# Six more seven-product pairs inside the attention steps, with the weights' sums made by DMAs

### Which function is being tuned?

```python
for l in range(2):
    h = rms_norm(x, pre_norm_g[l])
    proj = h @ w_in[l]                       # [512, 1024] @ [1024, N_IN]
    (a_val, a_glu, a_gate, b_q, b_f, b_i, b_gate,
     c_xbc, c_dt, c_z, d_cq, d_ckv, d_kr, d_gate) = split(proj)
    y_a = conformer_conv_branch(...)         # 31 taps, layer norm, 256x256 product
    y_b = hgrn2_branch(...)                  # gated linear recurrence
    y_c = ssd_branch(...)                    # 4-tap convolution, state space
    y_d = mla_branch(...)                    # 4 heads of latent attention
    y = concatenate([y_a, y_b, y_c, y_d]) @ w_out[l]
    x = x + rms_norm(y, post_norm_g[l])
```

### What was edited?

Tiles 10 to 21 become six more pairs of seven products: one or two products stand at each place where a half stood. ScalarE copies every product (eight copies of 128x256 a pair) where it copied a tile of 128x512. VectorE adds the products up at six places inside the attention (`mix_added`) and makes the four sums of the inputs ahead of the layer's first gate; the gates of branch b and some taps come earlier. VectorE's sums of the weights (`weight_sum`, `out_weight`) go: for all 22 pairs of both layers GpSimd issues DMAs, some of them accumulating, that write the sums to a scratch tensor in DRAM, a pair at a time, from the first Gelu of the network on; SyncE loads three full slots and a half one for each pair. The clearing of the tile BS stands behind all these DMAs. The small matmuls with ones for the norms write 64 rows each, and ScalarE reads them in twice as many instructions. Signs of some sums are turned and the rows of the output weights are ordered anew.

```diff
+MIXED = (10, 12, 14, 16, 18, 20)
 LATE = (22, 24, 26)
-LATE_DST = {22: 26, 24: 24, 26: 22}
-LATE_ORDER = (0, 1, 2, 3, 5, 4, 6)
-OUT_ORDER = [(0, 0), (0, 3), (1, 0), (0, 1), (0, 2), (0, 4), (0, 5), (0, 6), (1, 3), (1, 1), (1, 2), (1, 4), (1, 5), (1, 6)]
+LATE_DST = {10: 2, 12: 4, 14: 10, 16: 12, 18: 14, 20: 20, 22: 26, 24: 24, 26: 22}
+PAIRS = MIXED + LATE + (NPROJ, NPROJ + 2)
+PRODUCTS = (0, 1, 2, 3, 5, 4, 6)
+USE = {j: PRODUCTS for j in PAIRS}
+USE[NPROJ] = (0, 3, 4, 5, 2, 1, 6)
+MIXES = [(j, x) for j in MIXED for x in PRODUCTS]
+MIX_PLACES = [2, 2, 1, 2, 2, 2, 2, 1, 2, 2, 2, 1] * 2
+MIX_PLACES = [MIXES[sum(MIX_PLACES[:p]):sum(MIX_PLACES[:p + 1])] for p in range(len(MIX_PLACES))]
+NADDED = len(MIXED) + 8
+OUT_ORDER = [(g, x) for g in range(2) for x in USE[NPROJ + 2 * g]]
+
+
+def place_of(j, x):
+
+    return divmod(USE[j].index(x), 2)
+
+
...
-        LATE_W = {22: (PJ2[:, 22, :], PJ2[:, 23, :], PJ2[:, 19, :]), 24: (CA[:, 0, :], CA[:, 1, :], PJ2[:, 16, :]),
-                  26: (PJ2[:, 19, :], R[:, 0:SEQ], POSF[:, :])}
         LATE_GT = {j: GT[0 if j == 24 else 1] for j in LATE}
+        LATE_GT |= {j: PJ2[:, 22 - 2 * (y % 2):24 - 2 * (y % 2), :] for y, j in enumerate(MIXED)}
+        LATE_GT[20] = PJ2[:, 16:20:3, :]
+        GATE_GT = {20: GT[0], 22: GT[1], 24: GT[0], 26: GT[0]}
...
+        def load_source(l, j, y):
+
+            slot_ = a["wst"][LAYER0 + (NPROJ + KD) * l + j]
+            if j not in PAIRS or USE[j][2 * y:2 * y + 2] == (0, 1):
+                return slot_
+            if y == 3:
+                return weight_blocks(l, j)[3]
+            return a["wsum"][l, PAIRS.index(j), y]
+
...
+                for k, (j, y) in enumerate(LOADS):
+                    if (j, y) == (PAIRS[0], 1):
+                        sp.wait_ge(SEMS["w_sums"], 16 * (NSUMS // LAYERS) * (l + 1))
+                    load(LAYER0 + NLOADS * l + k, load_source(l, j, y))
+                    if (j, y) == (4, 0):
...
-                def half(i):
-
-                    part(10 + i // 2, 4 * (i % 2), 4 * (i % 2) + 4)
+                def mix(p):
+
+                    for j, x in MIX_PLACES[p]:
+                        late(j, x)
 
                 def late(j, *products):
 
-                    r0, r1 = j % WSLOTS, (j + 1) % WSLOTS
-                    s1, s2, s4 = LATE_W[j]
-                    a11, a12, s3, a22 = ring[:, r0, 0:512], ring[:, r0, 512:1024], ring[:, r1, 0:512], ring[:, r1, 512:1024]
-                    left = (a11, a12, s2, s1, s4, s3, a22)
                     right = (HN[:, 0:4, HF[0]], HN[:, 4:8, HF[0]], SIDE[:, 1], SIDE[:, 0], HN[:, 4:8, HF[1]], SIDE[:, 2], SIDE[:, 3])
                     for x in products:
                         b = late_bank(l, j, x)
-                        if x == 0:
-                            slot(r0)
-                        if x == 2:
-                            slot(r1)
-                            pe.wait_ge(*n("sa_ready", 2 if j == 22 else 1))
-                        if x == 5:
+                        y, z = place_of(j, x)
+                        if z == 0:
+                            slot(ring_at(l, j, y))
+                        if (j, x) == (PAIRS[0], 2):
                             pe.wait_ge(*n("sa_ready"))
                         take(b)
                         for k in range(4):
-                            ins = mm(bank(b)[:, 0:256], left[x][:, k * P:k * P + P], right[x][:, k, :],
+                            ins = mm(bank(b)[:, 0:256], pair_block(l, j, x)[:, k * P:k * P + P], right[x][:, k, :],
                                      start=(k == 0), stop=(k == 3))
-                            if k == 0 and x == 0:
-                                freed(ins, (j - 1) % WSLOTS)
-                            if k == 0 and x == 6:
-                                freed(ins, r0)
+                            if k == 0 and z == 0:
+                                freed(ins, (ring_at(l, j, y) - 1) % WSLOTS)
                         ins.then_inc(SEMS[f"ba{b}"], 1)
 
                 def d_sums():
                     pe.wait_ge(*n("d_tok"))
                     take(2)
-                    for b in range(2):
-                        ins = mm(bank(2), c("ones"), SQD[:, b, :], start=(b == 0), stop=(b == 1))
-                    ins.then_inc(SEMS["ba2"], 1)
-                    take(3)
-                    mm(bank(3), c("ones"), SQD[:, 2, :], start=True, stop=True).then_inc(SEMS["ba3"], 1)
+                    half_ones = c("ones", 0, 64)
+                    mm(bank(2)[0:64], half_ones, SQD[:, 0, :], start=True, stop=False)
+                    mm(bank(2)[64:128], half_ones, SQD[:, 2, :], start=True, stop=True)
+                    mm(bank(2)[0:64], half_ones, SQD[:, 1, :], start=False, stop=True).then_inc(SEMS["ba2"], 1)
 
...
+                    low, high = slice(0, 64), slice(64, 128)
+                    take(4)
+                    take(5)
+                    for rows, cc, b, o in ((low, 0, 4, low), (high, 0, 5, high), (low, 1, 4, high), (high, 1, 5, low)):
+                        ins = mm(bank(b)[o], c("ones")[rows, 0:64], SQB[rows, cc, :], start=True, stop=True)
+                        if cc:
+                            ins.then_inc(SEMS[f"ba{b}"], 1)
 
...
                     d_score(h, 2)
-                    half(6 * h)
+                    mix(6 * h)
...
-                full(3)
-                released(af(RD[:, 1, :], bank(3), ACT.Ln, bias=epsc[:, 0:1], scale=1.0 / P), 3)
+                for x, width in ((0, 256), (1, P)):
+                    for rows in (slice(0, 64), slice(64, 128)):
+                        ins = af(RD[rows, x, :], bank(2)[64 * x:64 * x + 64], ACT.Ln, bias=epsc[rows, 0:1], scale=1.0 / width)
+                released(ins, 2)
                 step(act.drain())
                 af(RD[:, :, :], RD[:, :, :], ACT.Exp, scale=-0.5).then_inc(SEMS["d_root"], 1)
...
+                    mix(6 * h)
                     d_exps(2)
                     if h == 3:
                         b_rect(5)
                     d_turned(0)
+                    mix(6 * h + 1)
                     d_exps(3)
-                    evac(10 + 3 * h, (2, 5, 12, 15)[h])
-                    if h == 1:
-                        mark("b_tok")
-                    if h >= 2:
-                        mark("c_in")
                     d_turned(1)
+                    mix(6 * h + 2)
...
+            pool.wait_ge(SEMS["o_norm"], 1)
+            pool.dma_start(PAR2[:, :, :], a["par2"]).then_inc(SEMS["par2_in"], 16)
+            pool.dma_start(SW[:, :], a["small"][0]).then_inc(SEMS["small_in"], 16)
+            pool.wait_ge(SEMS["ffg"], 1)
+            pairs = [(l, j) for l in range(LAYERS) for j in PAIRS]
+            sums = [0]
+
+            def sum_step(l, j, x, src, **how):
+                pool.dma_start(sum_block(l, j, x), src, **how).then_inc(SEMS["w_sums"], 16)
+                sums[0] += 1
+
+            def sums_landed():
+                pool.wait_ge(SEMS["w_sums"], 16 * sums[0])
+
+            for l, j in pairs:
+                a11, a12, a21, a22 = weight_blocks(l, j)
+                for x, src in ((3, a21), (2, a11), (5, a21), (4, a12)):
+                    sum_step(l, j, x, src)
+                sums_landed()
+                sum_step(l, j, 3, a22, accum_op=ALU.add)
+                sum_step(l, j, 5, a11, accum_op=ALU.add)
+                sums_landed()
+                sum_step(l, j, 2, sum_block(l, j, 3), accum_op=ALU.add)
+                sums_landed()
+                sum_step(l, j, 4, sum_block(l, j, 2), accum_op=ALU.add)
+                if place_of(j, 1) != (0, 1):
+                    sum_step(l, j, 0, a11)
+                    sum_step(l, j, 1, a12)
+                sums_landed()
+            assert sums[0] == NSUMS
 
             for l in range(LAYERS):
                 if l == 0:
-                    pool.wait_ge(SEMS["o_norm"], 1)
-                    pool.dma_start(PAR2[:, :, :], a["par2"]).then_inc(SEMS["par2_in"], 16)
-                    pool.dma_start(SW[:, :], a["small"][0]).then_inc(SEMS["small_in"], 16)
                     nc.gpsimd.memset(BS[:, :, :, :], 0.0).then_inc(SEMS["b_zero"], 1)
                     pool.wait_ge(SEMS["b_zero"], 1)
...
-                def weight_sum(j, x):
-                    r0, r1 = j % WSLOTS, (j + 1) % WSLOTS
-                    s1, s2, s4 = LATE_W[j]
-                    a11, a12, s3, a22 = ring[:, r0, 0:512], ring[:, r0, 512:1024], ring[:, r1, 0:512], ring[:, r1, 512:1024]
-                    if x == 0:
-                        for k in (j, j + 1):
-                            k += LAYER0 + (NPROJ + KD) * l
-                            dve.wait_ge(SEMS[f"w_ready{k % WSLOTS}"], 16 * (k // WSLOTS + 1))
-                        link(tt(s1, s3, a22, ALU.add))
-                        link(tt(s2, s1, a11, ALU.subtract))
-                    else:
-                        link(tt(s3, a11, s3, ALU.subtract))
-                        link(tt(s4, a12, s2, ALU.subtract))
-                    post("sa_ready")
 
...
```

(189 more changed lines are left out.)

119 lines of the change are left out of this document (41 added, 78 removed).

### What did one profiled run look like?

How to read it: one execution, slowest core, us unless ns; L and a number is a source line. 1 busy time by engine, 2 the same in 40 slices (tenths; PEclk the granted TensorE clock), 3 DMA queues, 4 the chain that set the end, 5 groups by cost and what they waited for, 6 DMA issues and landing times.

```text
span 1481.8 us, 19050 instructions
## 1 busy us (share of the span) xinstructions
PE 1459.8 (99%) x7324; PEld 1106.2 (75%) x7324; DVE 963.4 (65%) x1709; ACT 456.2 (31%) x950; POOL 43.6 (3%) x40
## 2 busy tenths in 40 slices
PE   9999999999999999999999999999999999999997
PEld 6886777888888888888888854555878845556875
DVE  6849477623778666777634257778784476877864
ACT  3674544430121111111100142233543342243442
POOL 0252000000000000000000000000000000000000
PEclk9999999999999999999999999999999999999999
DMA  5211111142113222222222232112132312111132
GB/s 218 86 43 58 57 58 58 58 162 86 71 58 115 85 86 86 85 86 86 85 86 95 73 118 71 43 58 72 44 127 87 115 57 71 43 58 43 58 123 77
DMA packets 38297, 120.10 MB, mean 81 GB/s; under 512 B 4000, under 2 KB 8352, under 8 KB 37696
## 3 DMA queue, kind: packets, MB, share of 16 engines
q1 hardware_dynamic: 37872, 116.66, 22.5%
q0 software_dynamic: 336, 2.23, 0.4%
HBM read 112.58 MB, written 6.29 MB: 80 GB/s over the span
## 4 chain that ended last, share of the span: by engine, by line
PE 91%; DVE 6%; DVEq 1%; issue 1%; ACT 1%; DMA 0%; SPq 0%; ACTq 0%
PE PS L865 21%; PE PS L962 16%; PE PS L932 9%; PE PS L685 5%; PE PS L536 5%; PE PS L1234 4%; PE PS L809 4%; PE PS L1411 3%; PE PS L990 3%; PE PS L1387 3%; PE PS L525 2%; PE PS L641 2%; PE PS L1033 1%; PE PS L1081 1%; PE PS L1049 1%; PE PS L779 1%
## 5 line engine op out<-in xcount | busy, mean ns | idle before, releaser
L962 PE MATMUL PS<-HN,ring 128*128 128x512 f32 x576 | 258.0, 595 | 0.0
L962 PEld LDWEIGHTS PS<-HN,ring 128*128 128x128 f32 x576 | 107.1, 190 | 120.9 <-issue 118.6
L865 PE MATMUL PS<-SC 128*128 128x257 f32 x624 | 144.0, 380 | 1.7 <-DVEq L2221 1.6
L1746 ACT ACTIVATE SC<-PS 128x257 f32<-128x257 f32 x60 | 23.1, 384 | 371.4 <-PE PS L865 292.3
L865 PEld LDWEIGHTS PS<-SC 128*128 128x128 f32 x624 | 118.2, 190 | 19.5 <-DVEq L2221 2.5
L2857 DVE SCALAR_TENSOR_TENSOR SC<-SC 128x512 f32<-128x512 f32 x120 | 90.1, 751 | 6.0 <-DVE SC L2840 1.0
L865 PE MATMUL PS<-HN,ring 128*128 128x257 f32 x352 | 79.8, 380 | 0.0
L865 PEld LDWEIGHTS PS<-HN,ring 128*128 128x128 f32 x352 | 66.8, 190 | 9.5
L536 PE MATMUL PS<-HN,ring 128*128 128x257 f32 (+1 forms) x320 | 71.6, 383 | 0.0
L536 PEld LDWEIGHTS PS<-HN,ring 128*128 128x128 f32 x320 | 60.4, 190 | 10.1 <-issue 1.0
L1234 PE MATMUL PS<-HN,ring 128*128 128x256 f32 x256 | 56.4, 380 | 0.0
(11 more groups left out here) (582 smaller groups left out, 2657.0 us busy)
## 6 DMA issues: line engine op xcount, KB each, us to landing
ring<-wst SPq DMA_DIRECT2D x188, 512.0 KB, 3.3
outT<-X SPq DMA_DIRECT2D x18, 256.0 KB, 4.4
X<-xT SPq DMA_DIRECT2D x16, 264.0 KB, 5.7
X<-outT SPq DMA_DIRECT2D x16, 256.0 KB, 5.0
V<-small POOLq DMA_DIRECT2D x2, 1024.0 KB, 7.1
outT<-X SPq DMA_DIRECT2D x4, 384.0 KB, 2.6
V<-s5w SPq DMA_DIRECT2D x1, 1280.0 KB, 10.5
consts<-cst SPq DMA_DIRECT2D x1, 1236.0 KB, 13.1
```

The source lines that it names most:

```text
L865: ins = mm(PS[at % 8 // 2][:, at % 2, 0:257], left[:, b * P:b * P + P], right[:, b, :], start=(b == 0), stop=(b == 3))
L962: ins = mm(bank(b), ring[:, r, i * P:i * P + P], HN[:, i, 0:SEQ], start=(i == 0), stop=(i == KD - 1))
```

### How fast was the old version?

| | |
|---|---|
| time, median of 3 runs | 1485.22 us (1484.84 to 1485.47) |
| profiled execution | 1483.91 us, span 1481.8 us |
| granted TensorE clock, mean | 0.999 |
| PE busy | 1459.8 us (99%), 7324 matmuls |
| DVE / ACT / POOL busy | 963.4 / 456.2 / 43.6 us |
| the first layer of the second block | about 880 to 1200 us of the span |
| first Gelu of the first block's network (L1739 ACT) | starts at 446.9 us |
| DVE first use of the cleared tile (L2908) | piece of the chain at 961.12 us |
| L1804 ACT, copy of 128x512 out of PSUM | 597 ns each |
| L1739 ACT Gelu, 22 of them | 446.9 to 693.9 us |

### What was expected?

TensorE was taken to bound the kernel in the second block. Gains of 10.5, about 2 and 4 us, 16 us in sum, less 6 us of waiting made it 10 us faster: 1475 us, between 1464 and 1493 us.

### What happened to the run time?

Change in run time: +3.0%.

The kernel after took 1531.59 us (median of 4 runs, 1521.69 to 1534.98), the kernel before 1485.35 us in the same series: a ratio of 1.030 (95% interval 1.027 to 1.034). It is 3% slower, outside the range given, and at the time (about 1533 us) that the prediction named for the case that the clearing comes late. The runs after are 13 us apart, those before 0.7 us.

The account below looks back on a forecast made before the run.

Parts of the forecast that it names:

- the case that the clearing comes late: At 26 us a pair GpSimd's DMAs end near 1019 us, clearing BS 58 us late; kernel about 1533 us; slower: chance 0.19.
- TensorE would win about 10 us net: Second block: 16 us gained from matmuls and idle time, less 6 us of new waiting in the attention.
- the clearing would come in time: GpSimd's DMAs for 22 pairs, from 447 us, would finish before VectorE wants BS near 961 us.
- its price for a pair of sums: On GpSimd's queue: four landings in a row at about 5 us each, 20 us a pair.
- the time at which the tile is wanted: VectorE would want BS near 961 us, which allows 23.4 us a pair.
- the slow outcome: The kernel after would be slower than before, most likely through the late clearing of BS; chance 0.19.
- The net gain: Over the whole kernel: 16 us gained less 6 us given back, 10 us faster; faster: chance 0.75.
- the work taken from TensorE: Twelve pairs as seven products: 7.0 us down to 6.1 us each, 0.87 us a pair, 10.5 us in all.
- what is given back: Attention steps pass through busier VectorE and ScalarE, so TensorE waits some 3 us more per layer, 6 us.

### Why was the prediction wrong?

**The main cause.** The clearing of one tile (BS, 1.8 us of GpSimd's time) was put behind 22 pairs of weight sums' DMAs in GpSimd's list. It ran at 997.57 us, VectorE had been waiting for it for 64.5 us, and TensorE then stood for 60.4 us. With the clearing alone moved back ahead of the DMAs the kernel took 1472.7 us against 1531.6 us: the place of this instruction cost 58.9 us (57.9 us when each time is set against the kernel before in its own series, 1484.3 and 1485.4 us). With the clearing in time the change makes the kernel 0.8% faster (ratio 0.9919, interval 0.9905 to 0.9934).

**Which step failed.** The forecast of 1475 us rested on two parts: TensorE would win about 10 us net, and the clearing would come in time. The second failed, by its price for a pair of sums and by the time at which the tile is wanted. The mechanism was seen, with the right number of rounds in a row. A round was priced at about 5 us, 20 us a pair, which ends the row near 887 us, from one load of 1024 KB that landed in 5.4 us; the other such load of the kernel before landed in 8.7 us, beside busier DMA engines. Measured were 25.0 us a pair. The first pair's four rounds took 6.5, 7.7, 4.1 and 5.7 us (from 447.86 to 454.40, 462.05, 466.19 and 471.92). The means over 22 pairs were 7.6, 7.5, 4.6 and 5.2 us: 5 us is right for the last two rounds, and the 5 us by which a pair was priced too low lie in the first two. These hold several issues, at 0.5 to 0.9 us of GpSimd each, and the wait after them counts from the last: about 1.6 and 0.9 us. The rest of their excess is slower landing. Whether that comes from several DMAs at a time, from DRAM as the target or from the accumulating was not tried.

**The bound was wrong too.** The tile was taken as wanted at 961.12 us, which allows 23.4 us a pair. That piece of the chain was read as VectorE's first use of the tile, and it is a later one. In the kernel before VectorE's wait for the tile stands behind the first line shown here, at about 943.7 us, and its first use is the second:

```profile
942.54 1.22 DVE L2893 TENSOR_TENSOR PJ<-PJ,SC 128x1024 f32<-128x1024 f32 x1
...
946.74 2.46 DVE L2908 COPY_PREDICATED SC<-consts,PS 128x512 f32<-128x512 int32 x2
```

The change brings this wait 9 us further forward: VectorE arrived at it at 999.41 - 64.49 = 934.9 us, which allows (934.9 - 447.9) / 22 = 22.1 us. At 25.0 us a pair the clearing would have been late by either bound; at 20 us it would have been in time by either. The margin was 2 to 3 us in 22, on a figure read from one DMA of another kind. For that, a chance of one in five for the slow outcome was too low, and the range held only the fast one.

**The 1533 us were luck in part.** For the case that a pair takes 26 us the prediction named 1533 us, and 1531.6 us were measured. It had the clearing at 1019 us and the tile wanted at 961 us, 58 us late. Measured were 997.6 and 934.9 us, with 64.5 us of waiting for VectorE: two errors of over 20 us that offset each other.

**How certain the cause is.** Three edits free the clearing in three ways: ahead of the DMAs, between the two layers' DMAs, and still last but with the DMAs begun 138 us earlier. They took 1472.7, 1472.7 and 1472.7 us. The last one leaves GpSimd's order as it is and shows that it is the time at which the clearing comes, 868 us instead of 998 us. With the DMAs and their sums left out, and the clearing early, the kernel took 1472.2 us, so their traffic is not a cause.

**Where the loss adds up.** The profiled spans of the kernel after and of the one with the clearing first are 1532.2 and 1469.2 us, 63.0 us apart. TensorE's wait is 60.4 us of it. The rest is its clock: the first 16 matmuls of 128x256 after the hole took 5.99 us, the usual group of 16 takes 3.67 us, 2.3 us more. The granted clock was 0.50 through the hole and in the first 4 us after it, 0.70 in the next 3.5, then 1.00. The Trainium skill, in "TensorE: Matmul & The Clock Gate" under "What's actually happening", calls the throttled state the default that activity releases; the trace agrees, with 0.50 after 55 us without a matmul. Nothing is lost or won behind that: the same group of 16 matmuls starts at 1014.66 us here and at 951.70 us with the clearing first, 63.0 us apart.

**The spread.** The runs after lie 13 us apart, while those of the variants that clear in time lie at most 4 us apart. That fits a time set by 88 landings in a row, each of which varies: from its first issue to its last the row took 546.0 us in the kernel after, 538.5 us with the clearing first and 555.1 us where it began early. The cause of the spread was not measured separately.

**The net gain was right by luck.** Without the late clearing the gain was put at 10 us and came out as 11.6 us (1484.3 to 1472.7 us). Two wrong terms of the sum offset each other. The first is the work taken from TensorE. A pair of tiles was priced at 16 matmuls of 0.436 us and its seven products at 28 of 0.218 us, which gave 10.5 us for twelve pairs. The counts are those of the program, and the times are those of records in the trace, which has two records for each of these matmuls:

```profile
L962 PE MATMUL PS<-HN,ring 128*128 128x512 f32 x576 | 258.0, 595 | 0.0
```

```profile
L1049 PE MATMUL PS<-X,ring 128*128 128x256 f32 x576 | 136.1, 384 | 1.3 <-ACT PJ L1885 1.3
L1049 PE MATMUL PS<-HN,ring 128*128 128x256 f32 x432 | 101.4, 385 | 0.0
L1026 PE MATMUL PS<-HN,ring 128*128 128x512 f32 x192 | 83.9, 593 | 0.0
```

The first line is of the kernel before, the others are of the one with the clearing first. The 24 tiles that became pairs, 8 matmuls each in the program, were 576 - 192 = 384 records, 32 a pair; the 18 pairs of both layers' input projections are 576 + 432 = 1008 records, 56 a pair. So a pair went from 32 x 0.436 = 14.0 us to 56 x 0.218 = 12.2 us, and twelve pairs give about 21 us, twice the term. TensorE's busy time fell by 19.2 us (1459.8 to 1440.6 us).

The second is what is given back. The forecast had 6 us more waiting of TensorE inside the attention and 4 us less ahead of the output projection, 2 us in all. Measured with the clearing first, its waits inside the attention rose from 1.2 to 9.4 us and those ahead of the output projection fell from 4.9 to 3.6 us, 6.9 us in all. The 19.2 us less these 6.9 are 12.3 of the 12.6 us by which the spans differ (1481.8 and 1469.2 us). The chain dates the gain: the unbroken run of 96 matmuls in the output pairs starts at 1099.44 us before and at 1092.54 us with the clearing first, 6.9 us earlier; in the second layer at 1422.95 and 1410.20 us, 12.8 us earlier.

Of the new waits 7.7 us over both layers stand ahead of the small products of branch b, on VectorE's and ScalarE's share of that branch. One of them is 3.15 us, and ends 0.1 us after VectorE has finished an operation that stands behind a scores step and four taps. Behind it the mean granted clock is 0.79 for 2.5 us and 0.76 for the next 5, and a group of 16 matmuls takes 4.67 instead of 3.51 us. Whether another order of VectorE's steps gives that back was not tried.

### What carries over to other kernels?

When work with a long row of waits is put on an engine that "has nothing to do", go through what stands behind it on that engine's list: one short instruction that another engine needs inherits the whole row. Price the row by rounds, each with its issues and its landing, and set it against the earliest wait for the result, in the order of steps after the change: the chain of work that ended last shows some uses of a tile, not the first. Count matmuls and their times in the same unit, both from the program or both from the trace. If the margin is a tenth of the row, treat both outcomes as likely, and put the short instruction first: here that is worth 4% at no measured cost.

### What did the runs show of the hardware?

DMAs of 256 KB from DRAM to DRAM on GpSimd's queue landed in 4.9 us (136 reading the weights, some accumulating) and 4.2 us (44 that accumulate within the scratch tensor) at the median. The two loads of 1024 KB into SBUF on the same queue took 5.4 and 8.7 us in the kernel before: a quarter of the bytes did not take a quarter of the time. The Trainium skill, in "DMA: Bandwidth & Descriptors" under "Anatomy of one DMA", gives a fit of 2.0 us and bytes / 436e3 for DMAs on this path; that would be 2.6 us for 256 KB, an estimate from the page. The medians here are 1.6 to 1.9 times that, so the measurement decides; how much of it is the DRAM at both ends, the accumulating or other traffic no run separates. Between 450 and 880 us the traffic was 172 to 189 GB/s with the sums' DMAs, in windows of 50 to 100 us, and 84 to 102 GB/s without. The ring's loads of 512 KB of plain weights landed in 4.0 us at the median with them and in 3.2 us without, and with four slots in the ring no matmul waited for a load.
